# Two-layer decoder trunk: order of unit and expert loads, router products turned, some low parts on another engine

**Trace summary.** How to read it: one execution, slowest core, us unless ns; L and a number is a source line. 1 busy time by engine, 2 the same in 40 slices (tenths; PEclk the granted TensorE clock), 3 DMA queues, 4 the chain that set the end, 5 groups by cost and what they waited for, 6 DMA issues and landing times.

```text
span 1022.8 us, 10357 instructions
## 1 busy us (share of the span) xinstructions
PE 842.1 (82%) x3920; PEld 616.7 (60%) x3920; DVE 479.6 (47%) x732; ACT 473.9 (46%) x688; POOL 406.0 (40%) x192
## 2 busy tenths in 40 slices
PE   4899996679939999995399999776799579999970
PEld 3666663457836676772277896454478456766740
DVE  1668538843264554431700004887714445554415
ACT  4536536653215566654412224765631145666621
POOL 2523312434024766752543341022323055667531
PEclk8999998799859999997599999875599679999995
DMA  7332251201536999968216222000010749999826
GB/s 277 132 115 75 73 205 57 65 21 42 202 123 243 344 357 370 357 229 324 84 44 240 87 83 83 1 1 1 0 62 8 281 157 357 343 375 358 319 85 246
DMA packets 35667, 174.58 MB, mean 171 GB/s; under 512 B 8320, under 2 KB 10016, under 8 KB 19360
## 3 DMA queue, kind: packets, MB, share of 16 engines
q1 hardware_dynamic: 23600, 152.10, 39.7%
q0 software_dynamic: 9984, 19.13, 5.4%
q10 hardware_dynamic: 2032, 2.67, 0.8%
HBM read 164.82 MB, written 24.25 MB: 185 GB/s over the span
## 4 chain that ended last, share of the span: by engine, by line
PE 64%; DVE 14%; DMA 7%; issue 5%; ACT 4%; POOL 4%; SPq 1%; DVEq 0%; POOLq 0%; PEldq 0%; ACTq 0%
PE ps L1444 32%; PE ps L1721 18%; PE ps L1637 7%; DMA ring<-in_units 4%; PE ps L1683 3%; POOL ring_low L486 2%; DMA arena<-expert_rows 1%; DVE small L1354 1%; DVE small L1142 1%; PE ps L1457 1%; ACT ring_high L675 1%; DMA xs_all<-xs_rows,small 1%; DMA expert_rows<-arena,small 1%; DVE expw L1350 1%; PE ps L1591 1%
## 5 line engine op out<-in xcount | busy, mean ns | idle before, releaser
L486 POOL TENSOR_TENSOR ring_low<-ring,ring_high 128x2048 fp32r<-128x2048 f32 (+1 forms) x27 | 117.2, 4341 | 203.3 <-ACT ring_high L675 203.3
L1444 PE MATMUL ps<-expw,memT 128*128 128x512 f32 (+1 forms) x288 | 122.7, 570 | 3.2 <-ACT arena L905 2.9
L1444 PE MATMUL ps<-expw_low,ring_high 128*96 128x512 f32 (+1 forms) x256 | 106.1, 414 | 10.8 <-issue 8.0
L1444 PE MATMUL ps<-hnT_low,ring_high 128*96 128x512 f32 (+1 forms) x256 | 100.6, 393 | 0.0
L1444 PE MATMUL ps<-expw_low,ring_low 128*96 128x512 f32 (+1 forms) x256 | 100.5, 393 | 0.0
L675 ACT ACTIVATE ring_high<-ring 128x2048 fp32r<-128x2048 f32 (+1 forms) x27 | 48.0, 1783 | 99.0 <-DMA ring<-in_units 97.6
L1444 PEld LDWEIGHTS ps<-expw,memT 128*128 128x128 f32 x288 | 52.2, 190 | 51.2 <-issue 50.4
L1721 PE MATMUL ps<-ring_high,arena_low 128*128 128x512 f32 x240 | 80.6, 404 | 2.8 <-DVE arena_low L1252 2.8
L530 POOL TENSOR_TENSOR expw_low<-expw,arena_low 128x2048 fp32r<-128x2048 f32 x12 | 61.9, 5154 | 36.2 <-ACT arena_low L655 36.2
L1721 PE MATMUL ps<-expw_low,arena_low 128*128 128x512 f32 x176 | 70.7, 402 | 0.0
L1721 PE MATMUL ps<-arena_low 128*128 128x512 f32 x192 | 65.2, 411 | 4.7 <-DVE arena_low L1252 4.7
(11 more groups left out here) (246 smaller groups left out, 1906.8 us busy)
## 6 DMA issues: line engine op xcount, KB each, us to landing
expw<-in_experts SPq DMA_DIRECT2D x76, 1024.0 KB, 8.6
ring<-in_units SPq DMA_DIRECT2D x29, 1024.0 KB, 4.8
ring<-in_experts SPq DMA_DIRECT2D x20, 1024.0 KB, 9.3
arena<-expert_rows SPq DMA_DIRECT2D x16, 512.0 KB, 7.2
xs_rows<-arena SPq DMA_DIRECT2D x8, 512.0 KB, 11.3
h<-in_x SPq DMA_DIRECT2D x4, 512.0 KB, 10.1
expw<-in_units SPq DMA_DIRECT2D x2, 1024.0 KB, 7.8
out<-xs_all SPq DMA_DIRECT2D x4, 512.0 KB, 2.6
```

The costliest lines, as they stand in the source:

```text
L486: pool.tensor_tensor(part(ring_lo, n), part(ring, n), part(ring_hi, n).bitcast(F32), ALU.subtract).then_inc(unit_lo, 1)
L1444: ins = mm(dst, lhsT, rhs, start=(k == 0), stop=(k == len(pairs) - 1))
```

**Starting point.**

- median of 3 runs: 1025.81 us (1025.49 to 1025.89)
- the profiled execution: 1024.54 us, span 1022.8 us
- TensorE busy (matmul): 842.1 us, 82%
- VectorE, ScalarE, GpSimd busy: 479.6, 473.9, 406.0 us
- GpSimd, low parts of units (L486): 27 times, 117.2 us busy, mean 4341 ns
- VectorE, low parts of experts, 128x2048 (L1043): 12 times, 33.0 us busy, mean 2747 ns
- ScalarE, high parts of units (L675): 27 times, 48.0 us busy, mean 1783 ns
- mean granted TensorE clock: 0.887 of full speed

**Reference program.**

```python
def rglru_mixer(u_x, u_gate, conv_w, conv_b, wa, ba, wx, bx, lam):
    xc = conv(u_x, conv_w) + conv_b                  # 4 taps, causal
    r, ig = sigmoid(xb @ wa + ba), sigmoid(xb @ wx + bx)   # 8 blocks of 96
    log_a = -LRU_C * r * softplus(-lam)
    a, b = exp(log_a), sqrt(-expm1(2.0 * log_a)) * (ig * xc)
    return scan(a, b) * gelu(u_gate)

def memory_attention(q_mem, mem_k, mem_v):
    s = einsum('bshd,bmhd->bhsm', qh, mem_k) * (MEM_HEAD_DIM ** -0.5)
    return einsum('bhsm,bmhd->bshd', softmax(s), mem_v)

def hier_moe(h, w_group, w_router, w1, w3, w2):
    g_logits, e_logits = t @ w_group, t @ w_router   # 4 and 16 columns
    # top-1 group, top-2 experts in it, gates from both softmaxes
    hid = silu(t @ w1) * (t @ w3) * gates
    return hid @ w2

for i in range(2):
    hn = rmsnorm(h, norm_mix_g[i])
    proj = hn @ (w_in_a, w_in_b)[i]                  # token mixer's inputs, q_mem
    h = h + concat([tok, memory_attention(q_mem, ...)]) @ w_out[i]
    h = h + hier_moe(rmsnorm(h, norm_ffn_g[i]), ...)
return rmsnorm(h, final_norm_g)
```

**Change tried.** The q unit and the first two output units are loaded ahead of the first expert. The low parts of units 5 to 9 are made by VectorE at the end of each round of the recurrence. GpSimd takes the q unit's and the first output unit's low parts between its puts, and ScalarE takes the second output unit's high part behind the last block. The router product has the 20 router columns stationary and streams the rows; its result (20x128) is copied to the upper half of the query tile by ScalarE and turned back by TensorE. The first tile's router product and the second tile's turn stand inside the last tile of the output projection. In the memory attention the scale 1/8 is in the queries and the negated maximum comes from one reduction.

```diff
@@ -64,6 +64,15 @@
     return n - 2
 
 
+def low_by_dve(n):
+    return INA + RING <= n < QMA
+
+
+def pool_lows(n):
+
+    return sum(not low_by_dve(k) for k in range(INA, n + 1))
+
+
 def vec_columns():
 
     at, out = 0, {}
@@ -217,6 +226,7 @@
         hidT = [mflat[:, 1024 + s * 256:1280 + s * 256].rearrange("p (f t) -> p f t", f=2) for s in range(2)]
         onesl = [gain[:, s * 256:(s + 1) * 256].bitcast(F16).rearrange("p (c t) -> p c t", c=NT) for s in range(2)]
         rsc = arena[:, 8192:9216]
+        lgT = kvq[0:NG + NE, 2 * 512:2 * 512 + T]
         comb = [[arena[:, (2 * t + r) * D:(2 * t + r + 1) * D] for r in range(2)] for t in range(NT)]
 
         lall = hflat[:, 0:256]
@@ -255,7 +265,7 @@
         def bank(i):
             return ps[:, i, :]
 
-        lg = ps[:, :, :].rearrange("p (t b) n -> p t b n", b=2)[:, :, 0, 0:NG + NE]
+        lg = ps[:, :, :].rearrange("p (t b) n -> p t b n", b=2)[:, :, 0, P:P + NG + NE]
 
         def part(r, n):
 
@@ -314,8 +324,9 @@
         x_tr, x_hi, x_lo, e_up, e_tanh, e_hid, e_ht, e_htev, e_down, e_yev, e_gate = (
             sem(n) for n in ("x_tr", "x_hi", "x_lo", "e_up", "e_tanh", "e_hid", "e_ht", "e_htev", "e_down", "e_yev", "e_gate"))
         turn_taken = sem("turn_taken")
+        r_lt, r_ltev = sem("r_lt"), sem("r_ltev")
         v_over, c_done = sem("v_over"), sem("c_done")
-        kv1_in = sem("kv1_in")
+        kv1_in, unit_lo_dve = sem("kv1_in"), sem("unit_lo_dve")
 
         v_product, v_stored, v_made, v_link, v_xfull, v_wfull, v_out, v_free = (
             [sem(f"{n}{i}") for i in range(2)]
@@ -384,13 +395,12 @@
                 load_unit(n)
             for j in range(2):
                 sp.dma_start(kv1_w[j], units[KV1 + j, :, :]).then_inc(kv1_in, 16)
-            for n in range(INA + RING, QMA):
+            for n in range(INA + RING, OUTA + 2):
                 load_unit(n)
             sp.wait_ge(job_mm, 8)
             load_up(0, 0)
             load_down(0, 0)
-            for n in range(QMA, OUTA + 3):
-                load_unit(n)
+            load_unit(OUTA + 2)
             load_gain(0)
             load_unit(OUTA + 3)
 
@@ -561,13 +571,16 @@
 
             powers(0)
             powers(1)
-            for n in range(INA, INB):
+            for n in range(INA, INA + RING):
                 low(n)
-                if INA + RING + 2 <= n < INA + RING + RB:
-                    put_chunk(n - INA - RING - 2)
-                if n == INA + RING + RB - 1:
-                    put_chunk(RB - 2)
-                    put_chunk(RB - 1)
+            for c in range(RB):
+                if c == RB - 3:
+                    low(QMA)
+                if c == RB - 2:
+                    low(OUTA)
+                put_chunk(c)
+            for n in range(OUTA + 1, INB):
+                low(n)
                 if n == OUTA + 2:
                     for j in range(CAT_PAIRS):
                         low_cat(0, j)
@@ -635,16 +648,32 @@
             def norm_ffn(L):
 
                 n = 2 + 2 * L
-                for t in range(NT + 1):
-                    if t < NT:
-                        act.wait_ge(o_ev, t + 1 + NT * L)
-                        squares(n, t, lambda t: xr[:, t, :])
-                    if t >= 1:
-                        b = 2 * (t - 1)
-                        act.wait_ge(n_tr, t + NORM_BASE[n])
-                        act.activation(hnT[:, :, (t - 1) * P:t * P],
-                                       ps[:, b:b + 2, :].rearrange("p b (k t) -> p (b k) t", k=KC // 2), ACT.Copy
-                                       ).then_inc(n_ev, 1)
+
+                def square(t):
+                    act.wait_ge(o_ev, t + 1 + NT * L)
+                    squares(n, t, lambda t: xr[:, t, :])
+
+                def rows_back(t):
+                    act.wait_ge(n_tr, t + 1 + NORM_BASE[n])
+                    act.activation(hnT[:, :, t * P:(t + 1) * P],
+                                   ps[:, 2 * t:2 * t + 2, :].rearrange("p b (k t) -> p (b k) t", k=KC // 2), ACT.Copy
+                                   ).then_inc(n_ev, 1)
+
+                def logits_stored(t):
+                    act.wait_ge(r_lt, t + 1 + NT * L)
+                    act.activation(lgT[:, t * P:(t + 1) * P], bank(2 * t)[0:NG + NE, 0:P], ACT.Copy).then_inc(r_ltev, 1)
+
+                for t in range(3):
+                    square(t)
+                rows_back(0)
+                logits_stored(0)
+                rows_back(1)
+                square(3)
+                rows_back(2)
+                for t in (1, 2):
+                    logits_stored(t)
+                rows_back(3)
+                logits_stored(3)
 
             def up_high_part(L, e):
 
@@ -663,10 +692,10 @@
             jobs = [0]
 
             def stored(pairs):
-                for dst, src in pairs:
+                for dst, src, *scale in pairs:
                     n = jobs[0]
                     act.wait_ge(job_mm, n + 1)
-                    act.activation(dst, src, ACT.Copy).then_inc(job_ev, 1)
+                    act.activation(dst, src, ACT.Copy, scale=scale[0] if scale else 1.0).then_inc(job_ev, 1)
                     jobs[0] += 1
 
             def high(n):
@@ -714,7 +743,7 @@
                 links[0] += 2
 
             def q_jobs():
-                stored([(qmT[:, c, :], bank(6 + c)) for c in range(2)])
+                stored([(qmT[:, c, :], bank(6 + c), DH ** -0.5) for c in range(2)])
 
             def b_jobs():
                 for c in range(HEADS // 2):
@@ -759,10 +788,12 @@
                     first(c)
                     if c >= 1:
                         second(c - 1)
-                    high(INA + c + RING)
+                    if c + 1 < RB:
+                        high(INA + c + RING)
                     if 2 <= c < 6:
                         second_kv_job(c - 2)
                 second(RB - 1)
+                high(INA + RB - 1 + RING)
 
             def block_out(j):
                 b = BLOCKS[j]
@@ -780,7 +811,7 @@
                         act.wait_ge(m_pt, i - 2 + MS * L)
                     for n in range(2):
                         last = act.activation(E[i % 3][:, n, 0:MEM], bank(2 * s + n)[:, 0:MEM], ACT.Exp,
-                                              bias=nmx[:, s, n:n + 1], scale=DH ** -0.5, accum_out=rsum[:, s, n:n + 1])
+                                              bias=nmx[:, s, n:n + 1], accum_out=rsum[:, s, n:n + 1])
                     last.then_inc(m_exp, 1)
 
                 def turned(i):
@@ -968,6 +999,7 @@
             skewed_bias()
             banks = [4 + j % 4 for j in range(24)] + [6, 7]
             pairs = [(dst, bank(b)[:, cols]) for b, (dst, cols) in zip(banks, b_jobs())]
+            pairs[24:] = [pair + (DH ** -0.5,) for pair in pairs[24:]]
 
             def store_unit(k):
                 of_unit = NT if k >= 6 else 2
@@ -1121,6 +1153,11 @@
                         conv(c)
                     if 1 <= c <= RB:
                         decay(c - 1)
+                    if INA + RING + c < QMA:
+                        n = INA + RING + c
+                        dve.wait_ge(unit_hi, split_before(n) + 1)
+                        dve.tensor_tensor(part(ring_lo, n), part(ring, n), part(ring_hi, n).bitcast(F32), ALU.subtract
+                                          ).then_inc(unit_lo_dve, 1)
 
             def subnorm(b):
                 dve.wait_ge(d_oev, HEADS * (b + 1))
@@ -1138,8 +1175,8 @@
                     if i < n:
                         s = i % 2
                         dve.wait_ge(m_s, i + 1 + MS * L)
-                        link(dve.tensor_reduce(mx[:, s, :], ps[:, 2 * s:2 * s + 2, 0:MEM], AXX, ALU.max))
-                        dve.tensor_scalar(nmx[:, s, :], mx[:, s, :], -DH ** -0.5, None, ALU.mult).then_inc(m_nmx, 1)
+                        dve.tensor_reduce(nmx[:, s, :], ps[:, 2 * s:2 * s + 2, 0:MEM], AXX, ALU.max, negate=True
+                                          ).then_inc(m_nmx, 1)
                     if i >= 1:
                         s = (i - 1) % 2
                         dve.wait_ge(m_exp, i + MS * L)
@@ -1425,7 +1462,10 @@
 
             def unit(n, k=KC):
 
-                pe.wait_ge(unit_lo, split_before(n) + 1)
+                if low_by_dve(n):
+                    pe.wait_ge(unit_lo_dve, n - INA - RING + 1)
+                else:
+                    pe.wait_ge(unit_lo, pool_lows(n))
                 return [r[:, n % RING, :].rearrange("p (k n) -> p k n", k=k) for r in (ring_hi, ring_lo)]
 
             def both_of(parts, *at):
@@ -1468,8 +1508,13 @@
                 if t == 0 and L == 0:
                     pe.wait_ge(small_in, 32)
                 pe.wait_ge(n_ev, t + 1 + NORM_BASE[2 + 2 * L])
-                ins = chain(bank(2 * t)[:, 0:NG + NE],
-                            ((hnT[:, k, t * P:(t + 1) * P], wgr[:, L, k, :]) for k in range(KC)))
+                chain(bank(2 * t)[0:NG + NE, 0:P],
```

(18 more changed lines are left out.)

**After the run.** Faster: a run takes 1.3% less time than it did.

The changed kernel takes 1012.43 us (median of 4 runs, 1009.14 to 1013.28) against 1025.73 us of the kernel before, which has a fourth run by now: a ratio of 0.9865, 95% interval 0.9842 to 0.9888, 13.3 us less. The profiled execution took 1013.28 us, span 1011.2. The forecast was 1002 us, between 993 and 1010: the direction came out, the size did not.

What follows compares the result with a forecast made beforehand. TensorE was taken to bound the recurrence before 137 us, then one ScalarE and VectorE chain up to the output projection. Terms 12.5 + 5 + 2.5 + 2 + 3 - 1 = 24 us gave 1002 us, between 993 and 1010.

Steps and rivals of the forecast that it cites:

- The attention's start: Recurrence end: expert loaded behind three units, ScalarE goes on at once; attention starts near 181 instead of 192, 11 to 14 us.
- the negated reduction removes the last sort outright: Memory attentions: scaling of the maxima, held up while GpSimd subtracts, disappears; 4 to 6 us in the first, 2 to 3 second.
- A term counted twice: Recurrence: VectorE operations no longer blocked by GpSimd's subtractions, since low parts leave GpSimd; 3 us gained.
- The loss of 1 us for the five subtractions: Recurrence: VectorE's five added subtractions, about 2.1 us each, go mostly into 26 idle us; 1 us lost.
- The router: Router: product stays near 3.61 us, copy and turn add 0.6, new order returns 1 to 2 a layer; 1 to 3 in all.
- The rival in which it gets slower: Recurrence: subtractions delay scans, TensorE waits 4 to 5 us in five rounds; logits' hop 2 a layer; 1029 us, slower 0.03.

**Why the direction was right and the size was wrong.**

The main cause of the 13.3 us is the order of the loads. Before, ScalarE took the q unit's high part in line and stood 13.5 us for it behind the 3 MB of the first expert, and VectorE stood as long; nothing of that kind is left. With only the expert put ahead again, the changed kernel took 1020.55 us and the output projection began at 221.2 instead of 210.7 us. With only the load order changed, and ScalarE's and GpSimd's order of work with it, the kernel before fell from 1026.76 to 1018.17 us.

- **The attention's start was right.** Forecast: TensorE's own work then ends near 175 us and the attention starts near 181 instead of 192, 11 to 14 us. Measured: the q product ended at 176.2 us, the first scores moved from 192.4 to 180.3 us, 12.1 us.
- **The step that failed: "the negated reduction removes the last sort outright", 5 us in the first attention and 2.5 us in the second.** It removed the operation that was held up, not what held it. Alone it shortened the attentions by 1.4 and 1.5 us, since VectorE's next operation with both inputs in SBUF, the multiplication by the reciprocals, then ended with GpSimd's subtraction (2.56 us instead of 0.69). The prediction had rightly read GpSimd's subtraction as what held the scaling, but booked the wait as if it would go with the scaling. Beside the new load order the rewrite gave about 3.5 us: the first attention took 33.5 us with the load order alone and 30.0 us with the rewrite added and all low parts still on GpSimd.
- **What the forecast did not see: the change moves a low part into the attention.** ScalarE takes the second output unit's high part behind the last block, so its low part falls together with that of the third: 8.97 us of GpSimd back to back from 181.0 us on. Before, the second unit's low part (4.60 us from 179.4 us) had ended ahead of the attention. With the load order alone the first attention grew from 28.3 to 33.5 us. In the changed kernel VectorE's first multiplication took 4.71 us and the first attention 30.4 us where 5 less than 28.3 were forecast, a miss of 7 us and the largest one. With these two low parts held until the attention's last multiplication it took 26.4 us and the kernel 1007.58 us.
- **A term counted twice.** 3 us were added for VectorE operations no longer blocked in the recurrence. Those after 148 us lie inside the 12 us of the earlier start, and those before it are hidden behind TensorE, busy for 90.8 of 92 us. With the five low parts back on GpSimd the kernel took 1011.29 us, the same within its interval of over 3 us either way, and its output projection began at 209.7 us, no later than the 210.7 of the changed kernel. VectorE's last convolution was still held for 4.46 us, by an output unit; TensorE waited 0.8 us for it. The loss of 1 us for the five subtractions, forecast at 2.1 us each and measured at 1.76, did not show either.
- **The router came out near its term, for another reason.** Forecast: 1 to 3 us in all, with as many column steps as before and the last tile's product near its 3.61 us at the low clock. Measured: 2.0 us in layer 0 and 1.2 us in layer 1 from the start of the output projection to the first turn of gathered rows, and the product took 1.94 us. Its 16 instructions stream 128 columns each instead of 20, which at a granted clock of 1.00 takes longer (1.94 against 1.69 us); what made it shorter is the clock. It read 1.00 up to 269 us, TensorE being busy for 5.26 of the 7 us before. In the kernel before it fell to 0.50 (1.2 of 2.4 GHz) at 272.7 us, ahead of that product, though TensorE had been busy for 6.06 of the 6.30 us before, with turns and with router products that stream 20 columns. Every kernel with this part shows 1.94 us there and every one without it 3.61 or 3.62. Whether the wider products or their new order keep the clock up stays open. The share of layer 0 is uncertain too: up to the start of the row gather the kernels without the part took 71.0 to 72.8 us and those with it 70.2 to 70.3. Alone the part measured 1024.82 against 1026.06 us.
- **The rival in which it gets slower** had VectorE's subtractions wait in line for each load and hold TensorE 4 to 5 us in each of five rounds. VectorE did stand 3.5 to 6.0 us ahead of each of the five subtractions, waiting for ScalarE's high part, but TensorE lost nothing in that stretch: it was busy for 90.80 us in both kernels.

In the profiled executions the sum is then 10.0 us at the start of the output projection, 3.2 for the router part and 1.5 for the second attention, 14.7; some 3 us are lost in later stages that the change does not touch, and the span is 11.6 us shorter (the profiled execution, 1013.28 us, was the slowest of the changed kernel's four). The second layer's first product took 13.65 instead of 12.52 us, at a granted clock of 0.81 instead of 0.90 around it, and the first load of the combination 9.24 instead of 8.09 us. The stretch through the sixteen experts varies from 182.5 to 185.4 us among kernels in which its code is the same, so I count this as drift of the clock's rise and of the transfers and not as an effect of the change; why a given run gets one or the other stays open.

"The shared pair is an exclusive lock, not a bandwidth split", says the Trainium skill, SBUF — State Buffer, section "SBUF: two separate sides", and it names VectorE operations in a two-port mode or with two SBUF inputs as those that the lock concerns. The traces agree, though no row shows the mode that an operation ran in: a two-column scaling took 7.70 us beside 8.96 us of GpSimd, and a 128x512 multiplication of two SBUF tiles 4.71 us beside 8.97 us, while reductions out of PSUM, which are neither, kept their 0.69 us beside the same subtractions.

**What to carry to other kernels.**

Look, in each queue that issues loads in order, for the large transfer that nobody needs soon ahead of the small one that an engine waits for in line; here the 3 MB went out 27 us later and no engine waited for them. Look then at what falls beside the stretch that now starts earlier, as one more low part fell into the attention here. When one engine's subtraction holds up another's small operation, ask which operation meets it next if that one is removed, and where a delayed low part will fall: the hold moves. What ended it here was to take the long operation out of the serial stretch, which then took 26.4 us instead of 30.4. Count a gain once, either as the earlier start of a stage or as the operations within it.

**What was not expected of the hardware.**

- A VectorE scaling of 128x2 elements, 0.17 us when free, took 7.70 us beside two GpSimd subtractions of together 8.96 us.
- Reductions out of PSUM (128x512) took 0.69 us beside GpSimd's subtractions, as without them, while a multiplication of two SBUF tiles of the same size went from 0.69 to between 1.84 and 4.71 us.
- A router product with 20 columns stationary and 128 streamed took 1.94 us at a granted clock of 1.00; before, with 128 stationary and 20 streamed, it took 1.69 us at 1.00 and 3.61 us at 0.50.
- Code that is the same in all kernels, from the first layer's row gather to its combination, took 182.5 to 185.4 us.
